# Two GpSimd waits ahead of a weight subtract removed in the output-projection stages of a three-layer block

### What does this kernel compute?

```
# first block, layers l = 0 and 1
y = jnp.concatenate([o_gla, o_diff], axis=-1).astype(x.dtype) @ w_out[l]
x = x + gate[:, None] * y
h = rms_norm(x, norm_g[l]) * (1.0 + scale[:, None]) + shift[:, None]   # next layer
proj = h @ w_in[l]
...
# second block
mixed = jnp.concatenate([y_att, y_conv, y_ssd], axis=-1) @ w_out[l]
x = x + rms_norm_2(mixed, norm_mix_post[l])
h = rms_norm_2(x, norm_ffn_pre[l])
u = causal_dwconv(h @ ffn_w_up[l], ffn_conv_w[l]) + ffn_conv_b[l]
```

### What does the change do?

In both output-projection stages GpSimd no longer waits for `s_last` (VectorE's subtract of the last token tile) before step 3 of the weights. What it still waits for in `w.low` is ScalarE's cast of the same weights. The other waits for `s_last` stay.

```
--- before.py
+++ after.py
@@ -2194,7 +2194,6 @@
                 pool.wait_ge(s_thi, i + 1)
                 pool.tensor_tensor(m.hT_lo[:, :, toks(i)], fi(i), m.hT_hi[:, :, toks(i)].bitcast(F32),
                                    ALU.subtract).then_inc(s_tlo, 1)
-            pool.wait_ge(s_last, 1)
             w.low(pool, 3)
 
         opening = Opening(w, s_keep, s_tlo, s_thi, s_last)
```

### Where does the old version spend its time?

One profiled execution on the slowest core, in us unless ns is written; L12 is line 12 of the kernel. 1 busy time (PEld: TensorE's weight loads), 2 busy tenths in 40 slices (PEclk: granted clock), 3 DMA queues, 4 the chain that ended last, 5 costly groups with the idle time before them and its releaser, 6 DMA issues. The chain is left out here.

```text
span 2549.1 us, 32879 instructions
## 1 busy us (share of the span) xinstructions
PE 2419.3 (95%) x13084; PEld 1963.1 (77%) x13084; DVE 1189.4 (47%) x1650; ACT 1012.0 (40%) x2123; POOL 627.8 (25%) x291
## 2 busy tenths in 40 slices
PE   6989999889999999899999998989999999999998
PEld 4777787778887777677888886668788888888886
DVE  5844304775643402685550565642644343433336
ACT  4434323673533423474534454554522121212123
POOL 2211120232321121132331130121333242423331
PEclk9999999899999999899999998999999999999999
DMA  7432110104202120003211000013111111111213
GB/s 238 132 116 70 39 50 1 34 3 157 73 28 89 42 66 17 19 16 116 83 50 54 29 1 9 22 55 115 59 50 50 50 50 50 41 59 34 66 48 143
DMA packets 130861, 154.54 MB, mean 61 GB/s; under 512 B 7308, under 2 KB 100883, under 8 KB 130709
## 3 DMA queue, kind: packets, MB, share of 16 engines
q1 hardware_dynamic: 129669, 152.44, 18.2%
q10 hardware_dynamic: 1040, 0.00, 0.0%
HBM read 135.65 MB, written 16.78 MB: 60 GB/s over the span
## 5 line engine op out<-in xcount | busy, mean ns | idle before, releaser
L809 PE MATMUL ps<-hT_hi,w_hi 128*128 128x512 f32 x1064 | 415.3, 390 | 4.4 <-PEq L269 2.8
L809 PE MATMUL ps<-hT_hi,w_lo 128*128 128x512 f32 x1064 | 414.8, 390 | 0.0
L809 PE MATMUL ps<-hT_lo,w_hi 128*128 128x512 f32 x1064 | 414.7, 390 | 0.0
L809 PEld LDWEIGHTS ps<-hT_hi,w_hi 128*128 128x128 f32 x1064 | 200.1, 188 | 46.6 <-issue 5.0
L809 PEld LDWEIGHTS ps<-hT_hi,w_lo 128*128 128x128 f32 x1064 | 200.1, 188 | 41.7
L809 PEld LDWEIGHTS ps<-hT_lo,w_hi 128*128 128x128 f32 x1064 | 200.1, 188 | 41.6
L745 POOL TENSOR_TENSOR w_lo<-ffn_raw,w_hi 128x2048 fp32r<-128x2048 f32 (+1 forms) x32 | 163.8, 5119 | 112.9 <-ACT w_hi L719 112.9
L3840 DVE TENSOR_SCALAR work<-work,fcols 128x1024 f32<-128x1024 f32 x44 | 33.2, 755 | 285.0 <-ACT work L3797 285.0
L3797 ACT ACTIVATE work<-ps 128x512 f32<-128x512 f32 x88 | 52.4, 597 | 273.1 <-PE ps L809 270.6
L719 ACT ACTIVATE w_hi<-ffn_raw 128x2048 fp32r<-128x2048 f32 (+1 forms) x32 | 59.6, 1864 | 247.1 <-PE ps L809 149.9
L3821 POOL TENSOR_TENSOR ffn_hid_lo<-work,ffn_hid_hi 128x1024 fp32r<-128x1024 f32 x22 | 64.9, 2949 | 337.5 <-ACT ffn_hid_hi L3811 337.5
(11 more groups left out here) (502 smaller groups left out, 5369.3 us busy)
## 6 DMA issues: line engine op xcount, KB each, us to landing
ffn_raw<-in_ffn_w_up SPq DMA_DIRECT2D x40, 512.0 KB, 5.1
mix_gla<-in_w_ada SPq DMA_DIRECT2D x32, 512.0 KB, 3.7
xres<-big SPq DMA_DIRECT2D x24, 512.0 KB, 2.6
difp_raw<-in_w_in SPq DMA_DIRECT2D x10, 1024.0 KB, 5.1
ffn_raw<-in_ffn_w_down SPq DMA_DIRECT2D x10, 1024.0 KB, 5.0
open_ada<-in_w_ada SPq DMA_DIRECT2D x8, 1024.0 KB, 10.0
gla_wraw<-in_w_in SPq DMA_DIRECT2D x8, 1024.0 KB, 6.0
big<-xres SPq DMA_DIRECT2D x2, 4096.0 KB, 15.7
```

Source lines behind the costliest of these rows:

```text
L809: mm = nc.tensor.matmul(out, l, r, start=(job.part != 1 and c == 0 and k == 0), stop=(job.evac and c == job.chunks - 1 and k == 2))
```

### How fast was the old version?

| what | value |
|---|---|
| median of 3 runs | 2546.79 us (2545.65 to 2550.85) |
| the profiled execution, its own time | 2550.85 us |
| its span in the profile | 2549.1 us |
| mean granted TensorE clock | 0.974 of full speed |
| PE busy | 2419.3 us, 95% |
| DVE (VectorE) busy | 1189.4 us, 47% |
| ACT (ScalarE) busy | 1012.0 us, 40% |
| POOL (GpSimd) busy | 627.8 us, 25% |
| weight subtracts of the changed stages, `w.low` (L2095) | 12, of 4.6 to 4.8 us |

### What was expected?

TensorE, busy 95% of the span, was taken to bound the kernel where the change acts. New stalls of 2.6 + 2.0 + 4.3 = 8.9 us at three handovers gave 2555.5 us, range 2549 to 2561.

### What happened to the run time?

Change in run time: +0.59%.

The changed kernel takes 2562.19 us, median of 4 runs (2561.32 to 2563.59), against 2546.22 us beside it (2543.14 to 2550.85). The ratio is 1.0059, interval 1.0047 to 1.0072: slower by some 15 us (12 to 18), and above the predicted range. One of the later executions of the changed kernel, at a mean granted TensorE clock of 0.837 instead of 0.97 to 0.98, took 2746.7 us and is left out of every median and comparison here.

A forecast was written before the change was run, and what follows sets the result against it.

The forecast's parts named there:

- The first step: At the handovers, VectorE and GpSimd take turns by instruction; a VectorE pass of 1.28 us alone took 2.90 beside GpSimd's subtract.
- The second step: New TensorE stalls for VectorE's last subtract: 2.6 us in the first gated handover, 2.0 in the second, 4.3 in the plain.
- The 2.0 of the second gated handover: New TensorE stall there taken as 2.0 us, for the same code with the copy at nearly the same distance.
- The step that failed: Over the three handovers, the added stalls of 2.6 + 2.0 + 4.3 = 8.9 us were counted as the whole loss.
- nothing is given back: After the handovers TensorE never waits for the weights that now come earlier, so their early arrival saves 0 us.

### Why the forecast of slower held and its size did not

**Main cause.** There are three handovers, places where an output projection ends and TensorE begins the next projection: two at the ends of the gated layers, one plain, ahead of the feed-forward part. There GpSimd's weight subtract of 4.6 us, started 1.9 to 3.5 us earlier, gets in the way of VectorE's cast and subtract of the last token tile, for which TensorE waits. In the profiled execution of the changed kernel TensorE's idle time at the three handovers grew by 2.7, 2.1 and 4.2 us, and the third accumulations that follow, 24 matmuls each, lost another 4.9 us in all, partly at half clock: 13.9 us of the measured 15 (12 to 18). In a second profiled execution it was 14.0, where the whole was measured as 12 us (9 to 16). With the weight subtract cut into eight instructions, and started as early, the kernel was within 0.22% of the one before (ratio 1.0010, 0.9998 to 1.0022); with the wait gone in only the gated stages, or only the plain one, it was slower by 0.37% and 0.29%.

**The first step, that VectorE and GpSimd take turns by whole instructions, held.** VectorE's cast of the last tile, 0.69 us alone, took 3.68 and 3.81 us in the gated handovers, ending about half a microsecond after the weight subtract. In the plain one the cast was already waiting while GpSimd finished a token subtract and got the first turn, and the subtract behind it took 5.39 us instead of 1.23. An instruction that is held up counts as busy for all of that time, so the conflict shows as long instructions, not as idle time. The Trainium skill (SBUF — State Buffer, "Who interferes with whom") calls this an exclusive lock on a port pair that the two engines share, held for the whole instruction, and counts `tensor_tensor` with both inputs in SBUF among those that contend. The trace agrees, with 5.39 us for such a subtract.

**The second step, the sizes of the stalls, held.** The forecast was 2.6, 2.0 and 4.3 us of new stall; the traces show 2.7, 2.1 and 4.2. What decided them was TensorE's slack: in the first gated handover of the kernel before, the last token tile was ready only half a microsecond before TensorE came to its wait, and in the plain one TensorE already stood idle for 1.65 us. The 2.0 of the second gated handover was stated without a working, but it follows from that handover's own times before in the same way: GpSimd free at 1270.85 us, TensorE at its wait at about 1275.4.

**The step that failed: the sum stopped where the stall ended.** It added the stalls alone and so left the third accumulation behind each of them at its old 5.4 us; a loss of clock behind a stall stood at nothing, without a reason. Behind each new stall that accumulation took 7.0 to 7.3 us, at a granted clock of 0.77 to 0.80, that is partly at 1.2 instead of 2.4 GHz. 8.9 us were forecast and 13.9 are seen at the handovers. The link to the stall was tested: with unneeded matmuls in the gaps VectorE was as late as ever, but the clock stayed at 1.00, the accumulations took 5.5 to 5.6 us, and the loss at the handovers was 9.6 us instead of 14.0. In the changed kernel the granted clock was 0.50 from 1278.6 to 1282.0 us, while TensorE was busy, behind a stall of 2.10 us. By the Trainium skill (TensorE: Matmul & The Clock Gate, "What's actually happening"), the clock has these two levels, and how busy the array has been sets which one holds. The trace agrees, with 0.50 behind that stall and 1.00 at the same place with the gap filled. Not every stall did it: the waits of 1.65 us in the kernel before, and of 0.66 and 2.04 us with the subtract in pieces, were followed by full clock. What sets the 2.04 us apart from the 2.10 stays open.

**That nothing is given back held.** TensorE has no wait for weights in the accumulations behind the handovers, so that the earlier weights save nothing. Behind each handover the kernels before and after keep the same pace to within 0.1 us: 74.5 and 95.1 us from the third evacuation to GpSimd's last weight subtract of the projection in the gated ones, and 721.5 us to the end of the program in the plain one. The next loads hardly moved: in the first gated handover they begin to be issued 6.33 us after the last cast is asked for, before 6.68.

**What stays open.** About 1 us of the measured 15, well inside the interval, is assigned to nothing. In whole-program time what the low clock costs was not resolved: filling the gaps brought 1.6 us between medians, where the traces of the handovers differ by 4.3. One stretch of attention that no change touches is enough to hide it: with its granted clock at 0.81 or 0.92 over the same 90 us, the way from the second handover to the third took 544.5 or 536.8 us.

### What carries over to other kernels?

A wait on an engine with little to do may be what keeps its long instruction out of a short critical one: before removing it, look for what runs on VectorE in the time that GpSimd's instruction moves into, and compare the length of a GpSimd instruction with the slack of what VectorE owes to TensorE. If early work is wanted all the same, cut it into short instructions. And add to a new TensorE stall what the matmuls behind it may lose to a lower clock; here that was half as much again.

### What had not been expected of the hardware

Stalls of only 2.1 to 2.7 us in a nearly saturated TensorE were followed by half clock in each of the three profiled executions that had them, and the matmuls behind them lost 1.8 to 1.9 us apiece. The stall of 5.8 us in the plain handover cost no more in two executions (1.3 to 1.4 us each) and 2.3 us in a third, where the mean granted clock over 8 us was 0.69: the length of the stall did not set the price. Cutting the subtract had a price of its own: eight pieces of 256 columns took 7.03 us instead of 4.62, their turns behind VectorE included.
